# A chunked RWKV-7 scan: products, masks, w and the state update in smaller pieces at steps of their own

## The edit

The joint steps are cut up. In the numbers of one pair's own steps:

| piece | before | after |
|---|---|---|
| product with beta, of the next slot | 4 | 4 |
| product with kappa, of the next slot | 4 | 5, once beta's mask is done |
| `ab_mask` / `a_t` | 4 / 4 | 4 / 5 |
| `kr_mask` and the first guess | 5 | 6 |
| `w_products` | 4, both units | one unit at 6, the other at 0 of the next slot |
| `w_copy` | 5 | 1 of the next slot |
| `u_products` | 1, ahead of `inverted` | 1, behind it |
| `state_products` | 2 | 2 |
| `turns`, and the copy of them | 6, 7 | 7 (behind the last products of the step), 0 of the next slot |
| the state's sum | 3 | 3 |
| switch, `enter` | 3 | 4 |

On VectorE, `newton` of either pair now stands ahead of the state's work in the step. `kr` is held twice, and the residual takes the place of `inv` in memory, so that the SBUF does not grow. The number of steps stays the same. The core of the diff, most of it in full:

```diff
-    U_STEP, STATE_STEP, AFTER_STEP, PRODUCTS_STEP, KR_STEP, TURN_STEP = 1, 2, 3, 4, 5, 6
+    U_STEP, STATE_STEP, AFTER_STEP, BETA_STEP, KAPPA_STEP, W_STEP, TURN_STEP = 1, 2, 3, 4, 5, 6, 7
-        ab, kr = ph.sb("alpha_beta", [P, HP, 2, CH]), ph.sb("alpha_kappa", [P, HP, 2, CH])
+        ab, kr = ph.sb("alpha_beta", [P, HP, 2, CH]), ph.sb("alpha_kappa", [P, 2, HP, 2, CH])
-        er = ph.sb("residual", [P, HP, 2, CH], F32R)
+        er = inv
...
             for now in steps():
                 for p, i, s in now:
+                    if s == 0 and 1 <= i <= S_OF:
+                        turned(p, i - 1)
+                    if s == U_STEP and i >= 1:
+                        w_copy(p, i - 1)
                     if s == U_STEP + 1 and i >= 1:
                         u_copy(p, i - 1)
-                    if s == PRODUCTS_STEP + 1 and i >= 0:
-                        w_copy(p, i)
-                    if s == TURN_STEP + 1 and 0 <= i < S_OF:
-                        turned(p, i)
...
             def ab_mask(p, i):
-                dve.wait_ge(m_ready[p], 2 * (i + 1))
+                dve.wait_ge(m_ready[p], 2 * i + 1)
...
+            def a_turned(p, i):
                 dve.wait_ge(ab_ready[p], i + 1)
                 dve.tensor_tensor(atr[:, i % 2, pair(p)], ab[:, pair(p)], for_pair(k.ident[:]), ALU.add).then_inc(at_ready[p], 1)
 
             def kr_mask(p, i):
-                if i:
-                    dve.wait_ge(w_ready[p], i)
-                dve.copy_predicated(kr[:, pair(p)], keep(0), products_of(C_BANK, 1)).then_inc(kr_ready[p], 1)
+                dve.wait_ge(m_ready[p], 2 * (i + 1))
+                if i >= 2:
+                    dve.wait_ge(w_ready[p], i - 1)
+                dve.copy_predicated(kr[:, i % 2, pair(p)], keep(0), products_of(C_BANK, 1)).then_inc(kr_ready[p], 1)
...
-            def after(p, i):
+            def add(p, i):
                 wait()
                 dve.wait_ge(st_ready[p], i + 1)
                 to = from_b if i == S_OT - 1 else state
-                wait(done(dve.tensor_tensor(to[:, pair(p)], left[:, pair(p)], of_pair(p, 2 * CH, HD), ALU.add)))
+                done(dve.tensor_tensor(to[:, pair(p)], left[:, pair(p)], of_pair(p, 2 * CH, HD), ALU.add))
+
+            def after(p, i):
+                wait()
...
                 for p, i, s in now:
-                    if s == AFTER_STEP and 1 <= i <= S_OF:
-                        after(p, i - 1)
-                    if s == PRODUCTS_STEP and i + 1 < SLOTS:
-                        ab_mask(p, i + 1)
-                    if s == KR_STEP and i + 1 < SLOTS:
-                        kr_mask(p, i + 1)
                     if s == NEWTON and i >= 0:
                         newton(p, i)
+                for p, i, s in now:
+                    if s == AFTER_STEP and 1 <= i <= S_OF:
+                        add(p, i - 1)
+                    if s == AFTER_STEP + 1 and 1 <= i <= S_OF:
+                        after(p, i - 1)
+                    if s == BETA_STEP and i + 1 < SLOTS:
+                        ab_mask(p, i + 1)
+                    if s == KAPPA_STEP and i + 1 < SLOTS:
+                        a_turned(p, i + 1)
+                    if s == KAPPA_STEP + 1 and i + 1 < SLOTS:
+                        kr_mask(p, i + 1)
...
-            def products(p, i):
+            def products(p, i, q):
...
+                if q:
+                    pe.wait_ge(ab_ready[p], i + 1)
+                src = (k.beta, k.kappa)[q]
...
-            def w_products(p, i):
+            def w_products(p, i, j):
...
                 for p, i, s in now:
-                    if s == U_STEP and i >= 1:
-                        u_products(p, i - 1)
-                    if s == PRODUCTS_STEP and i + 1 < SLOTS:
-                        products(p, i + 1)
-                    if s == TURN_STEP and 0 <= i < S_OF:
-                        turns(p, i)
+                    if s == 0 and i >= 1:
+                        w_products(p, i - 1, 1)
+                    if s == BETA_STEP and i + 1 < SLOTS:
+                        products(p, i + 1, 0)
+                    if s == KAPPA_STEP and i + 1 < SLOTS:
+                        products(p, i + 1, 1)
                 for p, i, s in now:
                     if i >= 0 and s == NEWTON:
                         newton(p, i)
                     elif i >= 0 and s:
                         inverted(p, i, s)
                 for p, i, s in now:
+                    if s == U_STEP and i >= 1:
+                        u_products(p, i - 1)
                     if s == STATE_STEP and 1 <= i <= S_OF:
                         state_products(p, i - 1)
-                    if s == PRODUCTS_STEP and i >= 0:
-                        w_products(p, i)
+                    if s == W_STEP and i >= 0:
+                        w_products(p, i, 0)
+                    if s == TURN_STEP and 0 <= i < S_OF:
+                        turns(p, i)
```

More of the change, by code:

```diff
@@ L1585, in steps @@
         def steps():
-            for n in range(SLOTS * STEPS + STEPS - PRODUCTS_STEP + APART):
-                at = [(p, *divmod(n - APART * p + PRODUCTS_STEP - STEPS, STEPS)) for p in PAIRS]
+            for n in range(SLOTS * STEPS + STEPS - BETA_STEP + APART):
+                at = [(p, *divmod(n - APART * p + BETA_STEP - STEPS, STEPS)) for p in PAIRS]
                 yield [(p, i, s) for p, i, s in at if n >= APART * p and i < SLOTS]
@@ L1672, in _ @@
                         level(p, i, s)
+            for p in PAIRS:
+                w_copy(p, LAST)
             for p in PAIRS:
@@ L1788, in _ @@
                     dve.copy_predicated(ab[:, pair(p)], keep(1), products_of(2 * p, 0)).then_inc(ab_ready[p], 1)
-                    dve.copy_predicated(kr[:, pair(p)], keep(1), products_of(2 * p, 1)).then_inc(kr_ready[p], 1)
+                    dve.copy_predicated(kr[:, (S_OF + d) % 2, pair(p)], keep(1), products_of(2 * p, 1)).then_inc(kr_ready[p], 1)
                 dve.wait_ge(y_ready, d + 1)
@@ L1827, in products @@
                     pe.wait_ge(tr_copied[1 - p], turned)
[L1828 to L1834, removed]
+                if q:
+                    pe.wait_ge(ab_ready[p], i + 1)
+                src = (k.beta, k.kappa)[q]
+                for u in units(p):
+                    for h in range(2):
+                        mm = pe.matmul(product(C_BANK, q, u, h), src[rows_of(h), u, cols(i)], k.alpha[rows_of(h), u, cols(i)],
+                                       start=True, stop=True)
+                mm.then_inc(m_ready[p], 1)
             def turns(p, i):
@@ L1896, in w_products @@
                 pe.wait_ge(kr_ready[p], i + 1)
[L1897 to L1903, removed]
+                u = units(p)[j]
+                pe.matmul(w_of(u), k.alpha[:, u, cols(i)], sm[:, i % 2, u].rearrange("p h v -> p (h v)"), start=True, stop=False)
+                for h in range(2):
+                    mm = pe.matmul(w_of(u)[:, rows_of(h)], kr[:, i % 2, u, h], k.v_tok[:, i, u, rows_of(h)], start=False,
+                                   stop=h == 1)
+                if j == 1:
+                    mm.then_inc(w_ready[p], 1)
             def u_products(p, i):
@@ L1948, in _ @@
                 for p, i, s in now:
+                    if s == U_STEP and i >= 1:
+                        u_products(p, i - 1)
                     if s == STATE_STEP and 1 <= i <= S_OF:
                         state_products(p, i - 1)
-                    if s == PRODUCTS_STEP and i >= 0:
-                        w_products(p, i)
+                    if s == W_STEP and i >= 0:
+                        w_products(p, i, 0)
+                    if s == TURN_STEP and 0 <= i < S_OF:
+                        turns(p, i)
+            for p in PAIRS:
+                w_products(p, LAST, 1)
             for p in PAIRS:
@@ L1979, in _ @@
                             pe.matmul(at[a:b], usb[:, i % 2, u, a:b], ab[:, u, h], start=False, stop=False)
-                            mm = pe.matmul(at[a:b], k.v_tok[:, i, u, a:b], kr[:, u, h], start=False, stop=True)
+                            mm = pe.matmul(at[a:b], k.v_tok[:, i, u, a:b], kr[:, i % 2, u, h], start=False, stop=True)
                 mm.then_inc(y_ready, 1)
```

## The program it belongs to

```python
def rwkv_scan(S0, r, decay, kk, a, k, v, reverse, emit):
    """S_t = S_{t-1} diag(w_t) - (S_{t-1} kk_t)(kk_t*a_t)^T + v_t k_t^T ;  y_t = S_t r_t."""
    xs = tuple(jnp.swapaxes(t, 0, 1) for t in (r, decay, kk, kk * a, k, v))

    def step(S, inp):
        r_t, w_t, kk_t, b_t, k_t, v_t = inp
        sa = jnp.einsum('bhij,bhj->bhi', S, kk_t)
        S = S * w_t[:, :, None, :] - sa[..., None] * b_t[:, :, None, :] + v_t[..., None] * k_t[:, :, None, :]
        if emit:
            return S, jnp.einsum('bhij,bhj->bhi', S, r_t)
        return S, None
```

## Baseline

| what | value |
|---|---|
| time, median of 3 (lowest to highest) | 2235.32 us (2217.6 to 2321.84) |
| the profiled execution: time | 2221.38 us |
| its span on the slowest core (8 cores: 2201.9 to 2219.6) | 2219.6 us |
| TensorE, VectorE, ScalarE busy over the span | 83%, 49%, 28% |
| the scan's chunk loop in the span | from about 1631 to 1955 us |
| the product of the residual (L1882), first and last start | 1655.2 and 1948.4 us |
| TensorE and VectorE busy from 1760 to 1784 us | 19.27 and 15.83 us of 24 |
| granted TensorE clock in the same stretch | 1.00 |

### Profiler output for the unedited kernel

The page is one execution under the profiler, slowest core; times in us unless marked ns, Lnnn a source line. Parts: engine busy times, 40 slices in busy tenths (PEclk is TensorE's granted clock), DMA queues, the critical chain, the costliest instruction groups (busy, mean ns, idle before and its releaser), DMA issues. The chain is left out here.

```text
span 2219.6 us, 27188 instructions; the slowest of 8 cores (2201.9 to 2219.6 us)
## 1 busy us (share of the span) xinstructions
PE 1844.5 (83%) x11411; PEld 1522.8 (69%) x11411; DVE 1098.2 (49%) x1849; ACT 626.1 (28%) x924; POOL 156.1 (7%) x140
## 2 busy tenths in 40 slices
PE   5999999999999999996689879965148787756787
PEld 2588888888888888883577568863037777644565
DVE  4643443443443443446310226636966666535675
ACT  2611111111111111115221321135334444414554
POOL 0000000000000000003400000001512121001000
PEclk8999999999999999997799889968569999968799
DMA  8332132132132131110110230210000000029682
GB/s 286 107 114 74 44 102 76 43 111 71 46 112 64 51 114 60 55 57 29 58 57 5 101 105 20 91 72 0 0 1 2 2 2 2 6 67 329 233 314 99
DMA packets 43258, 176.40 MB, mean 79 GB/s; under 512 B 6112, under 2 KB 9984, under 8 KB 35712
## 3 DMA queue, kind: packets, MB, share of 16 engines
q1 hardware_dynamic: 43136, 174.66, 23.9%
HBM read 169.10 MB, written 5.54 MB: 79 GB/s over the span
## 5 line engine op out<-in xcount | busy, mean ns | idle before, releaser
L166 PE MATMUL ffn_ps<-h_lo,ffn_w_hi 128*128 128x512 f32 (+1 forms) x1056 | 374.9, 355 | 3.1 <-DVE ffn_w_lo L691 3.1
L167 PE MATMUL ffn_ps<-h_hi,ffn_w_lo 128*128 128x512 f32 (+1 forms) x1056 | 374.7, 355 | 0.0
L168 PE MATMUL ffn_ps<-h_hi,ffn_w_hi 128*128 128x512 f32 (+1 forms) x1056 | 374.4, 355 | 0.0
L166 PEld LDWEIGHTS ffn_ps<-h_lo,ffn_w_hi 128*128 128x128 f32 x1056 | 200.4, 190 | 31.4 <-DVE ffn_w_lo L691 3.4
L167 PEld LDWEIGHTS ffn_ps<-h_hi,ffn_w_lo 128*128 128x128 f32 x1056 | 200.4, 190 | 27.6
L168 PEld LDWEIGHTS ffn_ps<-h_hi,ffn_w_hi 128*128 128x128 f32 x1056 | 200.2, 190 | 27.9
L753 DVE SCALAR_TENSOR_TENSOR first<-ffn_ps,gate,first 128x512 f32<-128x512 f32 (+1 forms) x264 | 170.5, 660 | 92.6 <-PE ffn_ps L168 92.6
L740 DVE TENSOR_TENSOR ffn_a_whole<-ffn_a_whole,ffn_ps 128x512 f32<-128x512 f32 (+1 forms) x66 | 39.5, 599 | 356.5 <-PE ffn_ps L168 355.3
L166 PE MATMUL ffn_ps<-ffn_a_lo,ffn_w_hi 128*128 128x512 f32 (+1 forms) x528 | 188.0, 356 | 5.8 <-DVE first L753 5.8
L167 PE MATMUL ffn_ps<-ffn_a_hi,ffn_w_lo 128*128 128x512 f32 (+1 forms) x528 | 187.1, 354 | 0.0
L168 PE MATMUL ffn_ps<-ffn_a_hi,ffn_w_hi 128*128 128x512 f32 (+1 forms) x528 | 186.8, 354 | 0.0
(11 more groups left out here) (398 smaller groups left out, 3492.2 us busy)
## 6 DMA issues: line engine op xcount, KB each, us to landing
ffn_raw<-in_w_ffn_dram SPq DMA_DIRECT2D x66, 512.0 KB, 5.3
first<-in_w_gu_dram SPq DMA_DIRECT2D x17, 1024.0 KB, 6.2
ffn_ada_w<-in_w_ada_late_dram SPq DMA_DIRECT2D x32, 512.0 KB, 4.3
row<-in_w_ada_late_dram SPq DMA_DIRECT2D x32, 512.0 KB, 4.5
ada_ada_w<-in_w_ada_dram SPq DMA_DIRECT2D x6, 2048.0 KB, 18.9
projection_raw<-in_w_rw_dram SPq DMA_DIRECT2D x15, 512.0 KB, 4.8
first<-in_w_gate_dram SPq DMA_DIRECT2D x6, 1024.0 KB, 19.2
first<-in_w_down_dram SPq DMA_DIRECT2D x6, 1024.0 KB, 6.5
```

The lines of the kernel that those rows point to most:

```text
L166: pe.matmul(out, whi, alo, start=start, stop=False)
L167: pe.matmul(out, wlo, ahi, start=False, stop=False)
L168: return pe.matmul(out, whi, ahi, start=False, stop=stop)
```

## Forecast, written ahead of the run

It took the scan's loop, some 320 us of 2220, as bound by the chain of levels, with neither TensorE nor VectorE full. Terms of +0.45 us a slot, about 6 us, were put at no net change: 2222 us, 2196 to 2243.

## On the chip

Change in run time: +3.1%.

| | before | after |
|---|---|---|
| median | 2227.49 us | 2295.88 us |
| lowest to highest | 2217.6 to 2321.84 us | 2285.02 to 2354.01 us |
| span of the profiled execution | 2219.6 us | 2283.2 us |
| ratio to before (95% interval) | | 1.0306 (1.0221 to 1.0391) |

The change makes the kernel 3% slower. In some executions the cores of one die are granted a lower clock and the time is some per cent longer; the highest times of the table are such, and the ratios leave them out.

The account below looks back on a forecast made before the run.

Parts of the forecast that it names:

- That a half slot is set by the chain of levels, and what is put between them: Scan's loop: neither TensorE nor VectorE is full; half a slot takes 11.7 us, set by level chain and work between levels.
- The sum of the new order, +6 us, then taken as 0: Scan's loop: -2.5 + 1.4 + 1.05 + 0.5 = +0.45 us a slot, about 6 us over 13 slots; put at no net change.
- the step that loses the state's work: VectorE's state update step, left with the 0.28 us sum: 0.8 us less where the second pair does Newton, otherwise 1.7 us less.
- The term for the switch and the entry beside the beta mask: VectorE's step receiving switch and entry (1.9 us), beside beta mask and a level: 3.1 us where it had 2.4, plus 0.7 us.
- The turns are named among the costs: TensorE, after Newton's products and just ahead of the next joining product: the turns take 0.6 us.
- the strongest rival: Scan's loop held only by TensorE's work, 9.6 us a half slot: 45 us earlier, about 2175 us; faster by over 2%, 0.05.
- That the durations of before hold in the new place: VectorE's switch and entry, moved one step later: counted at 1.9 us, as read from the rows before the change.
- That the clock stays at 1.00: TensorE in the scan's loop: unstated assumption; the forecast gives TensorE 80% busy and no term for its clock.

## Looking back

### Why the prediction was wrong

The prediction was no change, 2222 us, 2196 to 2243, with 0.03 for slower by over 2%; the change made the kernel 3.1% slower (2.5% in a later run).

**The main cause.** The moved turns (TensorE's transposes of `bk_to_end`, which GpSimd waits for before it writes that buffer again) let GpSimd's multiplications start a step later, under VectorE's switch and entry of the state. These stretched (an operation of 0.29 us took up to 1.245 us), TensorE was left waiting behind them, and after nine of the ten such stretches in the profiled core its granted clock fell from 1.00 to 0.50 of 2.4 GHz for 7 to 17 us. Shown by four runs against the kernel before: with GpSimd held until the entry was over, and nothing else moved, the changed kernel took 1.0014; with the turns alone put back it took 1.0052; the old kernel with GpSimd's multiplications delayed into the entry took 51 us more; and the changed kernel with its collision, but 24 added products to occupy TensorE, took 1.0082 with the clock at 1.00. Of about 56 us lost (1.0252 of 2219) some 3 us are the new order, 8 us the collision as a wait (give or take 7), and 45 us the lower clock (give or take 9).

**That a half slot is set by the chain of levels, and what is put between them: right.** In the trace after, a half slot that neither collision nor clock disturbs takes 11.74 to 11.93 us, where the mean before the change is 11.7 us; with a collision at full clock it is 12.63 us, with a fallen clock behind it 15.68 us and more.

**The sum of the new order, +6 us, then taken as 0: right in size.** Without the collision the changed kernel took 1.0014 of the one before (0.9999 to 1.0030), about 3 us. Single terms held too. In the step that loses the state's work, the prediction took off 0.8 us where the second pair does its Newton correction and 1.7 us in the other half slot. From VectorE's residual to the level behind the Newton sum it is 1763.40 - 1760.03 = 3.37 us before and 1779.80 - 1777.41 = 2.39 us after in the first of these, 1775.46 - 1771.43 = 4.03 us and 1796.26 - 1793.46 = 2.80 us in the other: 1.0 and 1.2 us less, 2.2 us together where 2.5 was forecast. The term for the switch and the entry beside the beta mask was too large: 3.1 us from level to level, where the changed kernel without a collision has 1798.73 - 1796.26 = 2.5 us and the run with GpSimd held 1783.12 - 1780.39 = 2.7 us, with a copy of 0.22 us that only this slot has. Part of the excess is that its 1.9 us, read off the trace before, already held a copy stretched to 0.63 us. The turns are named among the costs, 0.6 us of TensorE, but no term of the sum holds them. The gain that it named as the strongest rival, 25 x 1.8 = 45 us, doesn't follow from its own 9.6 and 11.7 us a half slot, which differ by 2.1. The VectorE timeline of the run with GpSimd held, free of the collision:

```profile
1780.39 0.42 DVE L1718 TENSOR_TENSOR sc_joined<-sc_ps,level 128x256 f16<-128x256 f32 x1 [0.33 <-PE sc_ps L1868]
1780.73 0.22 DVE L1769 COPY sc_state<-sc_held 128x128 f32<-128x128 f32 x1
1780.98 0.30 DVE L1752 COPY_PREDICATED sc_held<-switch,sc_state 128x128 f32<-128x128 uint8 x1
1781.32 0.30 DVE L1753 COPY_PREDICATED sc_state<-switch,row 128x128 f32<-128x128 uint8 x1
1781.66 0.60 DVE L1738 TENSOR_TENSOR sc_state_mid<-sc_state,decay 64x128 f32<-64x128 f32 x2
1782.29 0.29 DVE L1742 TENSOR_TENSOR sc_decayed<-sc_state,decay 128x128 f32<-128x128 f32 x1
1782.50 0.72 DVE L1699 COPY_PREDICATED sc_alpha_beta<-keep,sc_ps 128x512 f32<-128x512 uint8 x1
1783.12 0.74 DVE L1718 TENSOR_TENSOR sc_joined<-sc_ps,level 128x256 f16<-128x256 f32 x2
```

Copies, entry and decay take 1.85 us here; from the first predicated copy to the end of the entry's second operation it is 1.28 us, against 3.25 us in the collided stretch of the changed kernel (1780.13 to 1783.38 us).

**That the durations of before hold in the new place: wrong, and the step that failed.** The prediction took 1.9 us for the switch and the entry wherever they stand, and has no term for GpSimd, which is busy 9.77 us of 48 in the old loop. It counted the moved turns only as TensorE's work and did not ask what they release. What the runs showed in its place: switch and entry took 3.25 us in the collided stretch instead of 1.28, and TensorE waited behind them. The trace before held the hint: of two like predicated copies, the one over GpSimd's work took 0.63 us and the next one 0.30.

**That the clock stays at 1.00: wrong, by omission.** The prediction had TensorE at 80% busy and no term for a fall of the clock, so the only way out of the range that it worked out was to the fast side. The fall is the larger part, 45 of the 56 us. A steady 1.00 in the old rows is the state of that order; it is not a property of the loop. How near it was to a fall the rows do not tell: in the kernel before there is a piece of 4 us (1736 to 1740 us) with TensorE busy 2.26 us and the clock whole, and no fall behind it. Nor does a fall need the collision: the runs with GpSimd held, with the turns put back and with the added products each had one behind entries of normal length. The runs show the cause by what they change, not by a limit read off a row.

The Trainium skill, GPSIMD Engine Reference, Specifications, says that GpSimd's interfaces to SBUF are shared with VectorE, and names VectorE instructions in a 2-port perf mode or with two SBUF inputs as those that contend. The trace agrees for the entry, with two SBUF inputs (0.29 to 1.245 us), and for the copies in SBUF (0.30 to 1.02 us), and the levels, read from PSUM, kept 0.41 us. The Trainium skill, TensorE: Matmul & The Clock Gate, HAM oscillation, tells of a loop that loses TensorE's clock again in each round because it waits for data in each. The trace agrees in this pattern (the clock falls after nine of ten collisions, and comes back between them), with VectorE as what is waited for. The single waits are short here: from 1680 us to the fall at 1697 us none ahead of a TensorE instruction is longer than the 0.74 us of this line, and in the collision of 1780 us the longest is 1.11 us:

```profile
1696.28 0.71 PE L1848 MATMUL sc_ps<-alpha,first 64*128 64x128 f32 x8 [0.74 <-DVE sc_alpha_beta L1698]
```

### What to carry to other kernels

When a piece is moved, follow also what its end releases on engines that look idle: here the transposes that GpSimd waits for moved its work under VectorE's critical operations, and operations of 0.3 us grew to 1.2. In a latency-bound loop that keeps TensorE's clock whole, count a stretch in which TensorE is starved at more than its own length (here some 8 us as a wait, 45 us by the clock), and look at the granted clock of the stretch first when all instructions of TensorE seem to have become longer. The remedy can be one wait on the engine that has time, not a return to the old order.

### What the runs showed of the hardware that was not expected

- Two tensor operations with operands in SBUF, one on VectorE and one on GpSimd, do not share by halves: an entry operation of 0.29 us lasted up to 1.245 us, nearly the length of one GpSimd operation (1.05 to 1.31 us). The other way round, with GpSimd held in the changed kernel, VectorE's `a_t` (0.68 us, two SBUF inputs) ran over GpSimd's second multiplication, which then took 1.54 us instead of 1.05, while `a_t` kept its length:

```profile
1771.89 1.54 POOL L1601 TENSOR_TENSOR sc_bk_to_end<-first,decay 128x512 f32<-128x512 f32 x1
```

- Work that computes nothing made the kernel faster: 24 products of identities in a slot cost some 7 us of their own (0.31% of 2247; without a collision a half slot with them takes 12.76 us instead of 12.09) and kept the clock at 1.00 behind all ten collisions, so that the changed kernel went from 1.0252 to 1.0082 of the one before.
